# Moving 64 DRAM-to-DRAM table copies from SP's queue in the attention phase to ACT's queue in the next phase, with a second set of loads reordered

## The chip, the cores and the metric

The kernel runs on one core of a Trainium2 chip. The metric is the device time in microseconds of one execution: the median of three runs.

## The reference

Two layers of a hybrid backbone, each run on 1,024 latent tokens and 128 context tokens (1,152 token columns in all, width 1,024). A layer is a modulated RMS norm, one combined input projection `w_in`, three token mixers (a gated long convolution, a differential attention, a pooling mixer), their gates, and one output projection:

```python
h = rms_norm(x, p['norm_g']) * (1.0 + scale) + shift
proj = h @ p['w_in']
hy_u, hy_z, q, k, v, at_z, pl_u, pl_z, mg = jnp.split(proj, cuts, axis=-1)
y_hy = hyena_branch(hy_u, p) * jax.nn.silu(hy_z)
...
out = merged @ p['w_out']
return x + gate * out, kv
```

`shift`, `scale` and `gate` come from `silu(cond) @ w_ada + b_ada`. The long convolution is done by matrix products with constant transform tables.

## The kernel before

Each fp32 product is made of three fp32r products (high part by high part, and the two cross terms), so every weight tile has to be split: ACT rounds it to the high part, POOL subtracts to get the low part, and only then can TensorE (PE) use it.

A layer passes through six phases with a barrier between them: keys and values, `attention`, `mixers_in`, `long_conv`, `branches_out`, `output`. Each engine has its own instruction list in a phase and the lists are tied by semaphores. An engine, SP among them, takes its list strictly in order: an instruction that waits holds up all behind it. SP issues nearly all transfers. ACT issues one kind, the `w_mg` weights in `attention` (L2227).

`long_conv` reads 32 constant matrices (each as a high and a low half, 512 KB) from the scratch tensor `tables` in DRAM. `tables` is filled in `attention`: each of the four heads has steps u = 0 to 9, and in steps 1 to 8 SP issues one DRAM-to-DRAM copy (L2037) ahead of the stores of the gate tiles (L2009). That is 32 copies a layer, 64 in all.

`mixers_in` projects 28 weight tiles of 128 output channels, t = 0 to 27: 12 for the convolution branch (t < 12, `T_PL`), 4 for pooling, 12 gates. What one tile needs, by engine:

- PE: `proj(t)` (L1308), 72 matmuls of 384 columns into three PSUM banks, waits for the low part of tile t.
- ACT, in this order: `high(t + 2)` (L1346) splits the tile after next. It waits for the load of w(t + 2) and for the end of `proj(t)`. Then `evict_hy(t)` (L1355 to L1357) takes the result of `proj(t)` out of PSUM.
- POOL: the low part of tile t + 2 (L1410), right behind `high(t + 2)`.
- DVE, for t < 12: the short convolution (L1439 to L1449) on what `evict_hy(t)` wrote, then `modulation(2t)` and `modulation(2t + 1)` (L1429), which multiply a 512 KB block of `w_ada` with the conditioning and sum it up. They fill DVE's spare time with work for later phases.
- SP, step t of its loop: `load_w(t + 2)` (L1230), then `store_conv(t - 1)` (L1246, L1247, for 4 <= t - 1 < 12), then `load_ada(2t)` and `load_ada(2t + 1)` (L1260). There are 24 blocks of `w_ada` and two buffers for them, so `load_ada(i)` waits until `modulation(i - 2)` is done:

```python
def load_ada(i):
    if i >= 2:
        sp.wait_ge(S["ada"], 2 * (i - 1))
    sp.dma_start(araw[:, i % 2], A["w_ada"][l, i]).then_inc(s_ain[i % 2], 16)
```

Blocks 0 and 1 are loaded ahead of the loop, and so is w(2). w(0) and w(1) were brought in by the phase before.

Of the kernel before, what the change touches and what calls it, by code (L numbers as in the profile page):

```python
# [25 lines left out]
HEADS = 4  # L26
# [109 lines left out]
def build(nc, A, O):  # L136
    with ExitStack() as top:
        def keep(name, shape, dt=F32):
            return top.enter_context(nc.sbuf_tensor(name, shape, dt))

        def scratch(name, shape, dt=F32):
            return nc.dram_tensor(name, shape, dt).ap()

        ps = top.enter_context(nc.psum_tensor("ps", [P, 8, 512], F32))

        par = keep("par", [P, N_PAR])
        mod = keep("mod", [P, 24, 2])
        ident = keep("ident", [P, P])  # L150
        ones = keep("ones", [P, P])

        def pr(name, rows=P):
            a, b = PARS[name]
            return par[0:rows, a:b]

        x_state = scratch("x_state", [DEPTH + 1, P, KD, NT])

        mix = scratch("mix", [7, CT, P, NT])
        qk = scratch("qk", [2, HEADS, P, NT])  # L160
        vrows = scratch("vrows", [9, P, BR])
        gates = scratch("gates", [N_BRANCH * KD, P, NT])
        H_dram = scratch("H_dram", [DEPTH, 2, 8, P, 3, BR])
        Hp_dram = scratch("Hp_dram", [DEPTH, 2, P, 3, BR])
        hinv = scratch("hinv", [DEPTH, 2, P, CT * 2])

        tables = scratch("tables", [32, 2, P, BR])

        with phase(nc, "start") as ph:
            s_in = ph.sem("in")  # L170
            with nc.Block() as block:
                @block.sync
                def _(sp):
                    sp.dma_start(ident[:], A["ident"]).then_inc(s_in, 16)
                    sp.dma_start(ones[:], A["ones"]).then_inc(s_in, 16)
                    sp.wait_ge(s_in, 32)

        modn = keep("modn", [P, 2 * KD, 2])
        cond_kept = scratch("cond_kept", [P, 2, D_MODEL])
        sums = keep("sums", [P, NT // P])  # L180
        filters(nc, A, ps, modn, cond_kept, ident, ones, sums, x_state, H_dram, Hp_dram, hinv)
        with nc.Fori(0, DEPTH) as l, nc.sbuf_tensor("low", [P, CT, NT], F32) as low, \
                nc.sbuf_tensor("aux", [P, 4 * WHY], F32) as aux:
            qraw, kraw = (aux[:, 2 * i * NT:2 * (i + 1) * NT].rearrange("p (c n) -> p c n", c=2) for i in range(2))
            fold = aux[:, 0:2 * CT * FOLD].rearrange("p (a c n) -> p a c n", a=2, c=CT)
            with ExitStack() as hctx:
                def sb(name, shape, dt=F32, ctx=hctx):
                    return ctx.enter_context(nc.sbuf_tensor(name, shape, dt))

                hh = sb("hh", [P, KD, NT], F32R)  # L190
                hl = sb("hl", [P, KD, NT], F32R)
                fraw = sb("w_raw", [P, KD, P])
                fwh = sb("w_high", [P, 2, KD, P], F32R)
                fwl = sb("w_low", [P, 2, KD, P], F32R)
                with ExitStack() as qctx:
                    craw = sb("craw", [P, PAST // P, 2, 2, DH], ctx=qctx)
                    lam = sb("lam", [P, 4], ctx=qctx)
                    gain = sb("gain", [P, 1], ctx=qctx)
                    with nc.sbuf_tensor("w_raw1", [P, KD, P], F32) as raw1:
                        keys_values(nc, A, O, l, ps, par, pr, modn, mod, ident, ones, sums, x_state, hh, hl, low, qraw, kraw,  # L200
                                    craw, (fraw, raw1), fwh, fwl, lam, gain, qk, vrows)
                    attention(nc, A, O, l, ps, pr, ident, ones, qk, vrows, mix, hh, hl, low, qraw, kraw, craw, fraw, fwh,
                              fwl, lam, gain, gates, tables)
                mixers_in(nc, A, l, ps, pr, mod, modn, cond_kept, hh, hl, low, aux, fold, fraw, fwh, fwl, mix)
            long_conv(nc, A, l, ps, ident, low, fold, mix, H_dram, Hp_dram, hinv, tables)
            with ExitStack() as hctx:
                hh = hctx.enter_context(nc.sbuf_tensor("hh2", [P, KD, NT], F32R))
                hl = hctx.enter_context(nc.sbuf_tensor("hl2", [P, KD, NT], F32R))
                merged = hctx.enter_context(nc.sbuf_tensor("merged", [P, KD, NT], F32))
                wo = hctx.enter_context(nc.sbuf_tensor("w_out_raw", [P, 2, KD, P], F32))  # L210
                branches_out(nc, A, l, ps, low, hh, hl, mix, merged, wo, gates)
                output(nc, A, O, l, ps, mod, merged, hh, hl, wo, ones, sums, x_state)
# [969 lines left out]
T_PL, T_Z, T_END = 12, 16, 28  # L1182


def mixers_in(nc, A, l, ps, pr, mod, modn, cond_kept, hh, hl, v, aux, fold, fraw, fwh, fwl, mix):

# [1 line left out]
    with phase(nc, "mixin") as ph:  # L1190
        raw0 = ph.sb("raw0", [P, KD, P])
        u, conv = (aux[:, 2 * i * WHY:2 * (i + 1) * WHY].rearrange("p (b n) -> p b n", b=2) for i in range(2))
# [7 lines left out]
        yin = ph.sb("yin", [P, 2, NT])  # L1200
        zg = ph.sb("zg", [P, 2, NT])
        names = ("cw", "pw", "w0", "w1", "hi", "lo", "mm", "ev", "zero", "used", "st0", "st1", "sh0", "sh1", "pm", "pmm", "pout",
                 "pst0", "pst1", "y0", "y1", "gated", "zst0", "zst1", "dve",
                 "fold", "cond", "ain0", "ain1", "ada", "bada")
        S = {n: ph.sem(n) for n in names}
        s_w, s_st, s_sh, s_pst = (S["w0"], S["w1"]), (S["st0"], S["st1"]), (S["sh0"], S["sh1"]), (S["pst0"], S["pst1"])
# [17 lines left out]
        with nc.Block() as block:  # L1224
            @block.sync
            def _(sp):
# [43 lines left out]
                for t in range(T_END):  # L1270
                    if 3 <= t + 2 < T_END:
                        load_w(t + 2) if t >= 1 else None
                    if t == T_Z - 2:
                        load_y(0)
                        load_y(1)
                    if CT <= t - 1 < T_PL:
                        store_conv(t - 1)
                    for i in (2 * t, 2 * t + 1):
                        if 2 <= i < NA:
                            load_ada(i)  # L1280
                    if 0 <= t - T_PL - 1 < 2:
                        g = t - T_PL - 1
                        sp.wait_ge(S["pm"], g + 1)
                        sp.dma_start(share[:, g], A["share"][g + 2]).then_inc(s_sh[g], 16)
                    if 0 <= t - T_PL - 4 < CT:
                        store_pool(t - T_PL - 4)
                    i = t - T_Z - 1
                    if i >= 0:
                        store_gated(i)
                        if i + 2 < NZ:  # L1290
                            load_y(i + 2)
                store_gated(NZ - 1)
                for b in range(2):
                    sp.wait_ge(s_zst[b], 16 * (NZ // 2))
                    sp.wait_ge(s_st[b], 32 * CT)

            @block.tensor
            def _(pe):
# [40 lines left out]
            def _(act):  # L1339
# [46 lines left out]
                def pool_out_rest(g):  # L1386
                    act.wait_ge(S["pmm"], 2 * g + 2)
                    nc.scalar.activation(pout[:, g % 2, TS:NT], ps[:, 6, 0:TP], ACT.Copy,
                                         scale=pr("pool_scale")[:, g:g + 1]).then_inc(S["pout"], 1)

                high(1)
                for t in range(T_END):
                    if t + 2 < T_END:
                        high(t + 2)
                    if t < T_PL:
                        evict_hy(t)
                    elif t < T_Z:
                        evict_pool(t - T_PL)
                    else:
                        evict_z(t - T_Z)  # L1400
                    if 0 <= t - T_PL - 2 < CT:
                        pool_out(t - T_PL - 2)
                        pool_out_rest(t - T_PL - 2)
# [495 lines left out]


def attention(nc, A, O, l, ps, pr, ident, ones, qk, vrows, mix, hh, hl, low, qraw, kraw, craw, fraw, fwh, fwl,
              lam, gain, gates, tables):

# [4 lines left out]
    UNITS = [(u, u * P, 0, KEYS) for u in range(QT)] + [(QT, TS, KEYS, TP)]  # L1911
    TILES_H = N_BRANCH * KD // HEADS
    NCH = 3 * TILES_H
    N_TAB = 32 // HEADS
    T_BANK, X_BANK, TAIL_BANK = 6, 7, 2
    with phase(nc, "attn") as ph:

# [21 lines left out]
        og, sq, y = (spare[:, 3 * KEYS + i * G * P:3 * KEYS + (i + 1) * G * P] for i in range(3))  # L1939
        names = ("q", "v", "ctr", "kh", "kc", "kl", "kl1", "qh", "ql", "ql1", "cl", "vh", "vl", "nk", "nkst",  # L1940
                 "s", "max", "exp", "w", "tr", "wh", "wl", "pv", "o", "sum", "mean", "rt", "bc", "y",
                 "st", "dve", "fw", "fhi", "flo", "fmm", "fev", "fst0", "fst1", "tab")
        S = {n: ph.sem(n) for n in names}
        s_fst = (S["fst0"], S["fst1"])
        fills = {u: [(a, min(4, n // P - a)) for a in range(0, n // P, 4)] for u, _, _, n in UNITS}
# [38 lines left out]
        with nc.Block() as block:  # L1984
            @block.sync
            def _(sp):
# [36 lines left out]
                def body(h, last):  # L2023
# [9 lines left out]
                    sp.dma_start(O["new_k"][l, :, bass.ds(h * P, P)], nk[:]).then_inc(S["nkst"], 16)  # L2033
                    for u in range(NU + 1):
                        cs = STEP_CHUNKS[u]
                        if 1 <= u < NU:
                            sp.dma_start(tables[N_TAB * h + u - 1], A["dft_conv"][N_TAB * h + u - 1]).then_inc(S["tab"], 16)  # L2037
                        if u == NU:
                            store_y(h, 2)
                            store_gate(h, cs[0])  # L2040
# [17 lines left out]
                for b in range(2):  # L2058
                    sp.wait_ge(s_fst[b], 16 * (NCH * HEADS // 2 + 1))
                sp.wait_ge(S["fw"], 16 * (N_BRANCH * KD + 2))  # L2060
                sp.wait_ge(S["tab"], 16 * N_TAB * HEADS)

            @block.tensor
            def _(pe):
# [867 lines left out]
```

## Time and profile before

| | us |
|---|---|
| median of 3 runs | 3784.7 (3784.32 to 3784.86) |
| the profiled execution, its own time | 3784.86 |
| its span, first to last instruction | 3783.2 |
| `attention`, layer 1, about | 717 to 1264 |
| `mixers_in`, layer 1, about | 1267 to 1632 |
| `mixers_in`, layer 2, about | 2909 to 3294 |

Engine names: PE is TensorE's matmuls, DVE is VectorE, ACT ScalarE, POOL GpSimd, SP SyncE, and a q behind the name (SPq) is the engine's instruction queue. Busy time is an average over phases with different limits, so each phase has to be read by itself. "To landing" is the time from a transfer's issue to its data being there.

### The profile page before, as it was taken

Reading aid. Unit: us, or ns where it says so; the run is one execution under the profiler, and the core shown is the slowest. Engines: PE = TensorE matmul, PEld = TensorE weight load, DVE = VectorE, ACT = ScalarE, POOL = GpSimd, SP = SyncE. Lnnn points to the kernel's source line nnn. Section 1 sums busy time; section 2 is a strip of 40 time slices with the busy share of each in tenths; the row PEclk is TensorE's granted clock in tenths of the full one; section 3 lists DMA queues with packets and bytes.
Section 4 is the critical chain, followed back from the end, with each engine's and each line's share of the span. In section 5 each row is a group of like instructions: output and inputs, shape, how many; then the busy total and the mean of one; then the engine's idle time right before and its main releaser. Section 6 shows DMA issues by size and latency. Waiting matters only on the chain. (4 is left out here: it accounts for less than half of the span.)

```text
span 3783.2 us, 48485 instructions
## 1 busy us (share of the span) xinstructions
PE 3379.1 (89%) x18430; PEld 3132.1 (83%) x18430; DVE 1828.5 (48%) x2323; ACT 1107.9 (29%) x1765; POOL 803.6 (21%) x393
## 2 busy tenths in 40 slices
PE   2788969999999999988898799999999999888889
PEld 1566669798889999976788798888989999866889
DVE  7645533345445474257543231544543762377351
ACT  2343443244334212122112232443443111122111
POOL 3222113112211111222122221221121111112123
PEclk6688989999999999999999899999999999999999
DMA  6444342344333343365443433433423434466434
GB/s 205 148 134 128 122 161 91 115 117 124 95 104 100 130 166 132 126 217 199 163 146 133 153 131 117 119 102 100 129 90 116 155 138 142 158 207 204 147 115 167
DMA packets 210548, 524.36 MB, mean 139 GB/s; under 512 B 36388, under 2 KB 84133, under 8 KB 208966
## 3 DMA queue, kind: packets, MB, share of 16 engines
q1 hardware_dynamic: 203430, 496.28, 39.6%
q10 hardware_dynamic: 6912, 25.17, 2.5%
q8 instruction: 149, 2.44, 0.3%
q14 instruction: 57, 0.47, 0.0%
HBM read 392.69 MB, written 155.73 MB: 145 GB/s over the span
## 5 line engine op out<-in xcount | busy, mean ns | idle before, releaser
L2087 PE MATMUL ps<-hh,w_high 128*128 128x384 f32 x1152 | 414.0, 359 | 5.4 <-ACT attn_fout L2238 4.4
L2087 PE MATMUL ps<-hh,w_low 128*128 128x384 f32 x1152 | 394.4, 342 | 0.0
L2087 PE MATMUL ps<-hl,w_high 128*128 128x384 f32 x1152 | 392.9, 341 | 0.0
L1308 PE MATMUL ps<-hh,w_high 128*128 128x384 f32 x1344 | 310.3, 338 | 7.2 <-PEq L116 7.2
L1308 PE MATMUL ps<-hl,w_high 128*128 128x384 f32 x1344 | 306.5, 335 | 0.0
L1308 PE MATMUL ps<-hh,w_low 128*128 128x384 f32 x1344 | 306.3, 335 | 0.0
L2397 DVE TENSOR_REDUCE attn_nmax<-ps 128x1 f32<-128x1280 f32 x144 | 195.4, 1357 | 149.4 <-PE ps L2110 149.3
L2417 DVE TENSOR_TENSOR attn_wl<-ps,attn_wh 128x512 fp32r<-128x512 f32 (+2 forms) x200 | 117.4, 587 | 290.4 <-ACT attn_wh L2274 290.4
L1308 PEld LDWEIGHTS ps<-hh,w_high 128*128 128x128 f32 x1344 | 239.9, 188 | 11.6 <-POOLq L1407 7.8
L2264 ACT ACTIVATE low<-ps,attn_nmax 128x1280 f32<-128x1280 f32 x144 | 176.4, 1225 | 231.7 <-DVE attn_nmax L2397 231.7
L1308 PEld LDWEIGHTS ps<-hl,w_high 128*128 128x128 f32 x1344 | 240.6, 189 | 0.0
L1308 PEld LDWEIGHTS ps<-hh,w_low 128*128 128x128 f32 x1344 | 240.5, 189 | 0.0
L2087 PEld LDWEIGHTS ps<-hh,w_high 128*128 128x128 f32 x1152 | 222.9, 193 | 11.5 <-ACT attn_fout L2238 9.1
L2087 PEld LDWEIGHTS ps<-hl,w_high 128*128 128x128 f32 x1152 | 222.4, 193 | 0.0
L2087 PEld LDWEIGHTS ps<-hh,w_low 128*128 128x128 f32 x1152 | 221.2, 192 | 0.0
L2334 POOL TENSOR_TENSOR w_low<-w_raw,w_high 128x1024 fp32r<-128x1024 f32 x48 | 119.1, 2480 | 480.2 <-ACT w_high L2231 480.2
L2543 PE MATMUL ps<-hh,branch_wh 128*128 128x384 f32 x576 | 137.5, 347 | 42.1 <-POOL branch_wl L2586 42.1
L1766 POOL TENSOR_TENSOR conv_prod<-conv_prod 128x512 f32<-128x512 f32 x64 | 100.7, 1594 | 314.4 <-DVE conv_prod L1775 314.4
L1485 DVE TENSOR_TENSOR mixin_zg<-mixin_zg,mixin_yin 128x1152 f32<-128x1152 f32 x24 | 55.6, 2317 | 227.3 <-ACT mixin_zg L1374 227.3
L2238 ACT ACTIVATE attn_fout<-ps 128x384 f32<-128x384 f32 x144 | 70.9, 492 | 262.2 <-PE ps L2087 262.2
L2543 PEld LDWEIGHTS ps<-hh,branch_wh 128*128 128x128 f32 x576 | 106.3, 196 | 46.8 <-POOL branch_wl L2586 46.8
L2586 POOL TENSOR_TENSOR branch_wl<-branch_raw,branch_wh 128x512 fp32r<-128x512 f32 x48 | 75.8, 1581 | 319.0 <-ACT branch_wh L2560 319.0
(291 smaller groups left out, 7584.3 us busy)
## 6 DMA issues: line engine op xcount, KB each, us to landing
tables<-in_dft_conv SPq DMA_DIRECT2D x64, 512.0 KB, 4.2
gates<-attn_fout SPq DMA_DIRECT2D x144, 192.0 KB, 2.2
branch_gate<-gates SPq DMA_DIRECT2D x48, 576.0 KB, 4.0
w_raw<-in_w_mg ACTq DMA_DIRECT2D x48, 512.0 KB, 4.1
mixin_grow<-in_w_ada SPq DMA_DIRECT2D x48, 512.0 KB, 3.7
conv_dh<-tables SPq DMA_DIRECT2D x96, 256.0 KB, 2.9
conv_dl<-tables SPq DMA_DIRECT2D x96, 256.0 KB, 3.7
aux<-qk SPq DMA_DIRECT2D x64, 288.0 KB, 6.1
```

The costliest lines, as they stand in the source:

```text
L1308: last = pe.matmul(dst, w[:, b, k, :], x[:, k, cols], start=(k == 0 and n == 0), stop=(k == KD - 1 and n == 2))
L1485: dve.tensor_tensor(zg[:, i % 2], zg[:, i % 2], yin[:, i % 2], ALU.mult).then_inc(S["gated"], 1)
L1766: pool.tensor_tensor(prod[:, p % 2, 2 * b], prod[:, p % 2, 2 * b], prod[:, p % 2, 2 * b + 1], (ALU.subtract, ALU.add)[b]).then_inc(S["gp"], 1)
L2087: last = pe.matmul(ps[:, X_BANK, 0:CH], w[:, j % 2, k, :], x[:, k, (c % 3) * CH:(c % 3 + 1) * CH], start=(k == 0 and n == 0), stop=(k == K ...
L2238: nc.scalar.activation(fout[:, c % 2], ps[:, X_BANK, 0:CH], ACT.Tanh, scale=0.5).then_inc(S["fev"], 1)
L2264: nc.scalar.activation(dst[:, 0:n], flat[:, 1536 * c:1536 * c + n], ACT.Exp, bias=nmax[:, c:c + 1], accum_out=total[:, u % 2, c:c + 1]).th ...
L2334: pool.tensor_tensor(fwl[:, b], fraw[:], fwh[:, b].bitcast(F32), ALU.subtract).then_inc(S["flo"], 1)
L2397: dve.tensor_reduce(nmax[:, c:c + 1], flat[:, 1536 * c:1536 * c + n], AX_X, ALU.max, negate=True).then_inc(S["max"], 1)
L2417: dve.tensor_tensor(weights(wl, u, at, cnt), ps[:, T_BANK, 0:cnt * P].rearrange("p (k c) -> p k c", c=P), weights(wh, u, at, cnt).bitcast( ...
L2543: last = pe.matmul(dst, w[:, b, k, :], x[:, q, cols], start=(k == 0 and n == 0), stop=(k == CT - 1 and n == 2))
L2586: pool.tensor_tensor(wl[:, i % 2], raw[:, i % 2], wh[:, i % 2].bitcast(F32), ALU.subtract).then_inc(S["lo"], 1)
```

## The change

The 32 copies of a layer leave `attention`. They are issued in `mixers_in` by ACT, two behind each eviction of the tiles 0 to 15, with a semaphore `tab` of that phase. In the same phase the loads of `w_ada` change place in SP's loop: step t now issues blocks 2t + 2 and 2t + 3 instead of 2t and 2t + 1, and does so right behind `load_w(t + 2)`, ahead of `load_y` and `store_conv(t - 1)`.

```diff
@@ build
                     attention(nc, A, O, l, ps, pr, ident, ones, qk, vrows, mix, hh, hl, low, qraw, kraw, craw, fraw, fwh,
-                              fwl, lam, gain, gates, tables)
-                mixers_in(nc, A, l, ps, pr, mod, modn, cond_kept, hh, hl, low, aux, fold, fraw, fwh, fwl, mix)
+                              fwl, lam, gain, gates)
+                mixers_in(nc, A, l, ps, pr, mod, modn, cond_kept, hh, hl, low, aux, fold, fraw, fwh, fwl, mix, tables)
@@ mixers_in, SP
                 for t in range(T_END):
                     if 3 <= t + 2 < T_END:
                         load_w(t + 2) if t >= 1 else None
+                    for i in (2 * t + 2, 2 * t + 3):
+                        if i < NA:
+                            load_ada(i)
                     if t == T_Z - 2:
                         load_y(0)
                         load_y(1)
                     if CT <= t - 1 < T_PL:
                         store_conv(t - 1)
-                    for i in (2 * t, 2 * t + 1):
-                        if 2 <= i < NA:
-                            load_ada(i)
...
                     sp.wait_ge(s_st[b], 32 * CT)
+                sp.wait_ge(S["tab"], 16 * 32)
@@ mixers_in, ACT
+                def keep_table(i):
+
+                    for s in (2 * i, 2 * i + 1):
+                        act.dma_start(tables[s], A["dft_conv"][s]).then_inc(S["tab"], 16)
...
                     else:
                         evict_z(t - T_Z)
+                    if t < 16:
+                        keep_table(t)
@@ attention, SP
-                        if 1 <= u < NU:
-                            sp.dma_start(tables[N_TAB * h + u - 1], A["dft_conv"][N_TAB * h + u - 1]).then_inc(S["tab"], 16)
...
-                sp.wait_ge(S["tab"], 16 * N_TAB * HEADS)
```

## Rows read from the trace of the kernel before

**Rows 1.** The page: the span, and PE's busy time.
```profile
span 3783.2 us, 48485 instructions
...
PE 3379.1 (89%) x18430; PEld 3132.1 (83%) x18430; DVE 1828.5 (48%) x2323; ACT 1107.9 (29%) x1765; POOL 803.6 (21%) x393
```

**Rows 2.** Busy time by stretch: attention, mixers_in, attention of layer 2.
```profile
core 0: us, PE busy (x) PEld busy (x) DVE busy (x) ACT busy (x) POOL busy (x), PEclk, DMA share, GB/s
714.00:1250.00 536.00, 501.09 (x3039) 478.09 (x3040) 258.80 (x372) 223.01 (x393) 104.77 (x49) 0.97 0.36 105
1250.00:1632.00 382.00, 371.88 (x2116) 367.14 (x2114) 184.58 (x189) 69.08 (x103) 68.48 (x30) 0.99 0.40 138
...
2380.00:2912.00 532.00, 497.58 (x3062) 473.88 (x3061) 251.03 (x373) 221.21 (x393) 101.12 (x51) 0.99 0.36 107
```

**Rows 3.** A wait of PE in the first attention: us in total, times, longest.
```profile
PE ps L2087 <- ACT attn_fout L2238: 1.6, 3, 0.5
```

**Rows 4.** The page's transfers, and the copies' issue times in ns.
```profile
q1 hardware_dynamic: 203430, 496.28, 39.6%
...
tables<-in_dft_conv SPq DMA_DIRECT2D x64, 512.0 KB, 4.2
...
L2037 SPq DMA_DIRECT2D tables<-in_dft_conv x64: 515/566/2012, 733.5 to 2870.7; - x64
```

**Rows 5.** Timeline of ACT in mixers_in: start, duration.
```profile
1281.38 1.05 ACT L1346 CAST w_high<-mixin_raw 128x1024 fp32r<-128x1024 f32 x1 [13.34 <-PE ps L1308]
...
1283.29 0.28 ACT L1357 COPY aux<-ps 128x128 f32<-128x128 f32 x1
1293.86 1.05 ACT L1346 CAST w_high<-w_raw 128x1024 fp32r<-128x1024 f32 x1 [10.29 <-PE ps L1308]
...
1331.30 1.05 ACT L1346 CAST w_high<-mixin_raw 128x1024 fp32r<-128x1024 f32 x1 [10.30 <-PE ps L1308]
...
1418.65 1.05 ACT L1346 CAST w_high<-w_raw 128x1024 fp32r<-128x1024 f32 x1 [10.30 <-PE ps L1308]
```

**Rows 6.** Timeline of DVE: last instruction of the modulations of tiles 0 and 4.
```profile
1293.55 0.08 DVE L1429 DVE_READ_ACCUMULATOR2_ANT mod<- 128x1 f32 x1
...
1343.35 0.08 DVE L1429 DVE_READ_ACCUMULATOR2_ANT modn<- 128x1 f32 x1
```

**Rows 7.** Timeline of SP in mixers_in.
```profile
1291.15 2.98 SPq L1260 DMA_DIRECT2D mixin_grow<-in_w_ada  x2
1294.31 0.33 SPq L1230 DMA_DIRECT2D mixin_raw<-in_w_mix  x1
...
1338.39 0.35 SPq L1246 DMA_DIRECT2D mix<-aux  x1
1338.78 0.43 SPq L1247 DMA_DIRECT2D mix<-aux  x1
1340.95 3.00 SPq L1260 DMA_DIRECT2D mixin_grow<-in_w_ada  x2
1344.13 0.33 SPq L1230 DMA_DIRECT2D mixin_raw<-in_w_mix  x1
```

**Rows 8.** Timeline of POOL: the low part behind the split at 1281.38.
```profile
1282.51 2.40 POOL L1410 TENSOR_TENSOR w_low<-mixin_raw,w_high 128x1024 fp32r<-128x1024 f32 x1 [12.02 <-ACT w_high L1346]
```

**Rows 9.** Loads of w in mixers_in, 1285 to 1425: issue to landing.
```profile
DMA to landing us min/median/max: 4.1/4.4/5.5
```

**Rows 10.** The output phase: SP, then ACT, then landings of its 512 KB loads.
```profile
2045.28 0.43 SPq L2647 DMA_DIRECT2D out_y<-out_x  x1
2045.90 0.74 SPq L2639 DMA_DIRECT2D w_out_raw<-in_w_out  x1
...
2051.19 1.05 ACT L2665 CAST out_wh<-w_out_raw 128x1024 fp32r<-128x1024 f32 x1 [18.86 <-DMA w_out_raw<-in_w_out]
...
DMA to landing us min/median/max: 5.0/5.3/7.7
```

**Rows 11.** A stretch of branches_out, behind an idle PE of 3.2 us.
```profile
1891.60:1897.60 6.00, 5.98 (x25) 5.98 (x26) 2.44 (x2) 0.00 (x0) 0.00 (x0) 0.72 0.61 226
```

More of the change, by code:

```diff
@@ L1182, with mixers_in @@
 T_PL, T_Z, T_END = 12, 16, 28
-def mixers_in(nc, A, l, ps, pr, mod, modn, cond_kept, hh, hl, v, aux, fold, fraw, fwh, fwl, mix):
+def mixers_in(nc, A, l, ps, pr, mod, modn, cond_kept, hh, hl, v, aux, fold, fraw, fwh, fwl, mix, tables):
     with phase(nc, "mixin") as ph:
@@ L1202, in mixers_in @@
         names = ("cw", "pw", "w0", "w1", "hi", "lo", "mm", "ev", "zero", "used", "st0", "st1", "sh0", "sh1", "pm", "pmm", "pout",
-                 "pst0", "pst1", "y0", "y1", "gated", "zst0", "zst1", "dve",
+                 "pst0", "pst1", "y0", "y1", "gated", "zst0", "zst1", "dve", "tab",
                  "fold", "cond", "ain0", "ain1", "ada", "bada")
@@ L1901, in attention @@
 def attention(nc, A, O, l, ps, pr, ident, ones, qk, vrows, mix, hh, hl, low, qraw, kraw, craw, fraw, fwh, fwl,
-              lam, gain, gates, tables):
+              lam, gain, gates):
     NKEY = KEYS + TP
@@ L1913, in attention @@
     NCH = 3 * TILES_H
-    N_TAB = 32 // HEADS
     T_BANK, X_BANK, TAIL_BANK = 6, 7, 2
@@ L1941, in attention @@
                  "s", "max", "exp", "w", "tr", "wh", "wl", "pv", "o", "sum", "mean", "rt", "bc", "y",
-                 "st", "dve", "fw", "fhi", "flo", "fmm", "fev", "fst0", "fst1", "tab")
+                 "st", "dve", "fw", "fhi", "flo", "fmm", "fev", "fst0", "fst1")
         S = {n: ph.sem(n) for n in names}
```

## The prediction

> **What bounds the kernel now.** I read the page first: the reader is to see that PE is busy for 89% of the span and is the only engine near its limit [rows 1]. Then the busy times by stretch, because the change touches two phases only. PE is busy for 501 of 536 us in `attention` and for 372 of 382 us in `mixers_in` [rows 2]. So neither phase has much to give, and `mixers_in` has nothing: there PE only has to be fed. Third, PE's waits in `attention`, the phase the copies leave: none of them is for a transfer, and the one that could stand behind SP's stores, the wait for ACT's gate output, is 1.6 us [rows 3]. Last, the timelines of SP, ACT and DVE in `mixers_in`, to see how far ahead of its use each load is issued. This is where the order of SP's list counts, and it decides the forecast.
>
> In `mixers_in` the split of tile t + 2 starts when `proj(t)` ends, at 1281.38 for t = 0 and at 1418.65 for t = 11 [rows 5]. I call this moment H(t). Eleven tiles take 137.27 us, 12.48 us each, which is PE's own time. DVE finishes `modulation(2t + 1)`, D(t), at 1293.63, 12.25 us after H(0), and at 1343.43, 12.13 us after H(4) [rows 5, 6]. That is nearly the whole tile.
>
> Now SP. Today, in step t, it waits for `modulation(2t - 1)`, so until D(t - 1), and then issues w(t + 3): at 1294.31, 0.68 us after D(0), goes w(4), whose split is due at H(2) = 1306.3 [rows 5 to 7]. It has 12 us to land and needs 4.1 to 5.5 [rows 9].
>
> **The change part by part.** *Copies out of `attention`.* SP sheds 32 issues a layer of 0.566 us each [rows 4], 18 us of its own time. SP isn't waited for: what is queued behind a copy is a store of a gate tile, and who waits for that store is ACT and then PE, 1.6 us by the row above. I take 0 for this part. The bound is all of PE's idle time in both attentions, 34.9 + 34.4 = 69 us [rows 2]. Of layer 1's 34.9 us the row of rows 3 is the only part that can hang on the copies.
>
> *Copies into ACT's list.* Two issues a tile, at most 2.0 us each [rows 4], behind the last eviction, which ends 2.19 us after H(t) [rows 5]. ACT then idles for 10.3 us until the next split, and that idle time hides them. Without it they would cost 1.1 us a tile. Each copy lands in 4.2 us [rows 4], so both are over about 2.2 + 0.6 + 0.6 + 4.2 = 7.6 us after H(t), and the blocks of `w_ada` go out from 9.8 us on [rows 5, 7]. I take 0.
>
> By the Trainium skill ("Trainium Kernel Development and Optimization", Key Constraints) transfers issued by SP and by ACT run on the same 16 DMA engines and interleave, and another issuer only saves the sequencer's issue time. That speaks against a gain from the move to ACT as such. The sum stays the same with it, and its cost case is the third rival below.
>
> *Blocks of `w_ada` two earlier.* This is the costly part. Step t of SP now waits for `modulation(2t + 1)`, so until D(t), before it can go on to w(t + 3), which stands behind it in SP's list. w(t + 3) is therefore issued at D(t) + 0.68, about H(t) + 12.9, and its split is due at H(t + 1) = H(t) + 12.48. It's late before it is issued. And the lateness feeds itself: ACT's list has the eviction of tile t + 1 behind that split, DVE's convolution and modulations of tile t + 1 wait for the eviction, and SP waits for those modulations before w(t + 4). The loop load, split, eviction, convolution, modulation, load is closed, so what counts is its own length, not PE's:
>
> - w(3) to w(6): 12.25 (split to last modulation) + 0.68 (to the issue of w) + 4.4 (landing, median of rows 9) = 17.33 us a tile, four times: 69.3.
> - w(7): 12.13 + 0.70 + 4.4 = 17.23. The 0.70 is 1343.43 to 1344.13 [rows 6, 7].
> - w(8) to w(13): `store_conv` now stands between the blocks and w. Its two issues take 0.39 and, up to the next issue, about 0.56 more (0.62 from a like store to the load behind it) [rows 7, 10], so w goes out 1.65 us after D. It also queues behind 576 KB of stores and a 512 KB block. The nearest row is the output phase, where a 512 KB load goes out right behind two stores of 576 KB each: ACT starts on it 5.29 us after the issue, median landing 5.3 [rows 10]. 12.13 + 1.65 + 5.3 = 19.08, six times: 114.5.
>
> From H(0) to H(11) that is 69.3 + 17.2 + 114.5 = 201.0 us in place of 137.3: 63.8 us later.
>
> What is late next: from t = 11 on there are no blocks left to wait for, and w(14) is issued right behind w(13). `proj(13)` starts when the low part is there, 1.13 + 2.40 = 3.53 us after H(11) by the POOL row [rows 5, 8], and ends 12.48 us later, 16.1 us after H(11) with the handover. Today it ends 2 x 12.48 = 24.96 us after H(11), because PE is a tile behind the splits. So 8.9 us come back. PE then has no more late loads: w(15) has some 8 us of room, and the pooling tiles leave DVE idle enough to catch up.
>
> One term is added. PE now idles for about 5 us before `proj(13)`. Behind a shorter idle, 3.2 us, the granted clock was 0.72 over 6 us [rows 11], a mix of 2.4 and 1.2 GHz, which loses 6 x 0.28 = 1.7 us. It is paid once a layer. In the loop itself it is hidden: PE needs 12.5 + 1.7 us of 17 to 19.
>
> A layer: 63.8 - 8.9 + 1.7 = 56.6 us. Two layers: 113 us. The profiled execution took 3784.9 us in all, of which 3783.2 is the span, and it is the slowest of the three runs, 0.2 above the median, so nothing needs converting: 3784.9 + 113 = **3898 us, 3.0% slower**.
>
> Bounds of the unknown terms. Landing of w without stores: 4.1 to 5.5 [rows 9]. With stores: from 4.1, as if they did not count, to 7.7, the longest in the output phase [rows 10]. All at the low end and without the clock term: 2 x (5 x 0.3 + 6 x 1.2 + 1.7) = 21 us less, 3877. All at the high end: 2 x (5 x 1.1 + 6 x 2.4) = 40 us more, 3938. Medians over eleven tiles won't sit at either end.
>
> **The rivals.**
>
> *Faster.* The copies did hold up `attention`, through gate stores that landed late behind them. For it: a copy shares the queue with the stores. Against: PE waited for that output for 1.6 us only. It decides for a faster kernel only if `attention` gives back more than the 113 us, and all of PE's idle time there is 69. For a gain SP would also have to get past its late loads, and then at most 69 come off: 3716 us as a floor. 3 in 100.
>
> *No change.* The loads of w aren't held up, because some wait I count as blocking is already satisfied, and PE stays fed as now. It turns on D(t): were the modulations done 5 us earlier in the tile, w would land in time. DVE's rows say they aren't. 3785 us. 3 in 100.
>
> *More contention.* The copies are still moving when the blocks and w go out, and each w waits for two copies more. Queue 1 moved 496 MB in 39.6% of the span, 331 GB/s while moving [rows 1, 4], so two 512 KB copies are 3.2 us. Eleven tiles, two layers: 70 us more, 3968. It needs copies that last over 10 us in place of 4.2. 5 in 100.
>
> *PE falls to half speed and stays there.* By the rule of "TensorE: Matmul & The Clock Gate" in the Trainium skill (The HAM clock gate) idleness throttles PE and activity releases it. The trace agrees: 0.72 behind the idle, and 0.99 over `mixers_in`, where PE hardly idles [rows 2, 11]. As a mechanism here: PE idles 3 to 5 us in each tile of the loop, and if the clock did not recover within a tile, a tile would take 24.96 us at 1.2 GHz and PE would set the pace again. Twelve tiles a layer at 12.48 us more each is 150 us, twice: 4085 us. Rows 11 speak against it: the loss there was 1.7 us of a longer run of matmuls, and a PE that is always late is always busy. 3 in 100.
>
> **How the numbers follow.** The forecast has 86 in 100. Its own spread, from the landings, is most of 3880 to 3925, and this is also the range for 8 in 10, since the rivals together hold 14. A difference under 0.2% (8 us) can't be told from none. Slower: 86 + 5 + 3 = 94. Same 3, faster 3.
>
> **What would show it.** In the profile after: `w_high` L1346 waits for the load of `w_raw` and `mixin_raw` from in_w_mix, about eleven times a layer, in place of PE. The splits of the first twelve tiles stand 17.3, then 19.1 us apart. PE idles 3 to 5 us before tiles 5 to 13 and its share in `mixers_in` falls to near 0.85. The length of `attention` is unchanged within 2 us, and so is `long_conv`. It is wrong if the splits stay 12.48 us apart, if `attention` is over 5 us shorter, or if the granted clock is at half for whole tiles.

## The result, and the profile after

| | before | after |
|---|---|---|
| median, us | 3784.8 (4 runs) | 3904.5 (4 runs, 3897.8 to 3906.9) |
| ratio | | 1.031, 95% interval 1.0293 to 1.0328 |
| profiled execution, us | 3784.86 | 3909.5 |
| its span, us | 3783.2 | 3907.8 |

The change makes the kernel 3.1% slower. The forecast was 3898, in a range of 3880 to 3925.

Busy time by stretch of the kernel after, with the columns of [rows 2]: `attention`, the eleven tiles from the split at 1283 to the one at 1487, and six microseconds behind an idle of PE.

```profile
714.00:1250.00 536.00, 500.60 (x3034) 477.36 (x3035) 261.27 (x372) 223.37 (x394) 106.68 (x49) 0.97 0.26 74
...
1283.00:1487.00 204.00, 164.65 (x864) 161.45 (x862) 105.61 (x125) 24.06 (x44) 25.90 (x11) 0.90 0.47 162
...
1490.70:1496.70 6.00, 5.96 (x23) 5.97 (x24) 5.93 (x4) 1.39 (x4) 2.49 (x1) 0.64 0.58 218
```

`attention` kept PE as busy as before (500.6 us of 536, 501.1 in [rows 2]), while its DMA traffic fell from 105 to 74 GB/s. From the first gate output to the first split of `mixers_in` it took 541.4 us in layer 1 and 538.8 in layer 2, against 542.1 and 536.3 before: the copies' going gave nothing. In the eleven tiles PE is busy for 165 of 204 us.

Waits of the kernel after, 1250 to 1700, ACT's first and then PE's (us in total, times, longest):

```profile
ACT w_high L1347 <- DMA w_raw<-in_w_mix: 98.7, 6, 18.0
ACT w_high L1347 <- DMA mixin_raw<-in_w_mix: 82.0, 6, 17.1
...
PE ps L1309 <- POOL w_low L1418: 43.1, 10, 6.5
```

The split (L1347 here, L1346 before) waited for PE alone in [rows 5]. Now it waits for a load twelve times in this layer (eleven times for 14.8 to 18.0 us, the twelfth for 0.5), and PE waits for the low part of the weights ten times, 43 us.

ACT's timeline in the kernel after, a few of the splits, and the copies' issues:

```profile
1283.02 1.05 ACT L1347 CAST w_high<-mixin_raw 128x1024 fp32r<-128x1024 f32 x1 [14.29 <-PE ps L1309]
1283.17 1.23 ACTq L1395 DMA_DIRECT2D tables<-in_dft_conv  x2
...
1300.51 1.05 ACT L1347 CAST w_high<-w_raw 128x1024 fp32r<-128x1024 f32 x1 [15.30 <-DMA w_raw<-in_w_mix]
...
1370.41 1.05 ACT L1347 CAST w_high<-w_raw 128x1024 fp32r<-128x1024 f32 x1 [14.76 <-DMA w_raw<-in_w_mix]
...
1389.67 1.05 ACT L1347 CAST w_high<-mixin_raw 128x1024 fp32r<-128x1024 f32 x1 [17.08 <-DMA mixin_raw<-in_w_mix]
...
1487.21 1.05 ACT L1347 CAST w_high<-w_raw 128x1024 fp32r<-128x1024 f32 x1 [17.97 <-DMA w_raw<-in_w_mix]
...
1505.56 1.05 ACT L1347 CAST w_high<-w_raw 128x1024 fp32r<-128x1024 f32 x1 [13.46 <-PE ps L1309]
```

H(0), H(11) and the end of `proj(13)` in layer 2:

```profile
2986.29 1.05 ACT L1347 CAST w_high<-mixin_raw 128x1024 fp32r<-128x1024 f32 x1 [13.31 <-PE ps L1309]
...
3191.60 1.05 ACT L1347 CAST w_high<-w_raw 128x1024 fp32r<-128x1024 f32 x1 [18.11 <-DMA w_raw<-in_w_mix]
...
3209.43 1.06 ACT L1347 CAST w_high<-w_raw 128x1024 fp32r<-128x1024 f32 x1 [12.95 <-PE ps L1309]
```

In layer 1, H(0) is 1283.02 and H(11) 1487.21: 204.2 us for the eleven tiles that took 137.3 before. The first five are 17.5 us apart on average ((1370.41 - 1283.02) / 5), the last six 19.5. The end of `proj(13)`, at 1505.56, is 222.5 us after H(0), against 162.2 before (13 tiles of 12.48). That makes 60.3 us more in layer 1. In layer 2 it is 223.1 us against 162.2, 60.9 more. Together they are 121 of the 124.6 us by which the span grew.

SP's timeline in the kernel after, one step without stores and one with:

```profile
1292.78 2.98 SPq L1260 DMA_DIRECT2D mixin_grow<-in_w_ada  x2
1295.94 0.33 SPq L1230 DMA_DIRECT2D w_raw<-in_w_mix  x1
...
1379.99 2.98 SPq L1260 DMA_DIRECT2D mixin_grow<-in_w_ada  x2
1383.01 0.43 SPq L1246 DMA_DIRECT2D mix<-aux  x1
1383.49 0.43 SPq L1247 DMA_DIRECT2D mix<-aux  x1
1384.10 1.24 SPq L1230 DMA_DIRECT2D mixin_raw<-in_w_mix  x1
```

The last modulation of tile 0, and the first convolution behind a late split, on DVE:

```profile
1295.18 0.08 DVE L1437 DVE_READ_ACCUMULATOR2_ANT mod<- 128x1 f32 x1
...
1302.73 1.91 DVE L1447 TENSOR_SCALAR aux<-aux,mixin_cw 128x1154 f32<-128x1154 f32 x1 [7.47 <-ACT aux L1358]
```

The modulation ends at 1295.26. The first w of the loop is issued 12.92 us after H(0), later than the 12.48 us in which PE ends the next tile. Its split starts 4.57 us behind the issue, at 1300.51, and DVE's next convolution waits until the eviction behind that split is done. With the stores in between, the issue at 1384.10 is followed by the split at 1389.67, 5.57 us later.

### The profile page after: what moved, and what is told of

It is laid out like the page before. It is cut to its first block and busy times, and to the rows that moved or that the text cites. A ratio compares the mean times of both kernels' runs of the same rounds, so it can differ in the third digit from the quotient of the medians.

```text
span 3907.8 us, 48339 instructions
## 1 busy us (share of the span) xinstructions
PE 3423.0 (88%) x18430; PEld 3170.0 (81%) x18430; DVE 1835.4 (47%) x2323; ACT 1109.0 (28%) x1765; POOL 805.0 (21%) x393
## 5 line engine op out<-in xcount | busy, mean ns | idle before, releaser
L2090 PE MATMUL ps<-hh,w_high 128*128 128x384 f32 x1152 | 414.6, 360 | 5.5 <-ACT attn_fout L2241 4.4
L1309 PE MATMUL ps<-hh,w_high 128*128 128x384 f32 x1344 | 326.5, 352 | 91.0 <-POOL w_low L1418 83.8
L2090 PE MATMUL ps<-hh,w_low 128*128 128x384 f32 x1152 | 395.0, 343 | 0.0
L2090 PE MATMUL ps<-hl,w_high 128*128 128x384 f32 x1152 | 393.6, 342 | 0.0
L1309 PEld LDWEIGHTS ps<-hh,w_high 128*128 128x128 f32 x1344 | 250.2, 197 | 101.8 <-POOL w_low L1418 90.2
L1309 PE MATMUL ps<-hl,w_high 128*128 128x384 f32 x1344 | 318.2, 346 | 0.0
L1309 PE MATMUL ps<-hh,w_low 128*128 128x384 f32 x1344 | 315.7, 343 | 0.0
L1309 PEld LDWEIGHTS ps<-hl,w_high 128*128 128x128 f32 x1344 | 251.9, 197 | 0.0
L1309 PEld LDWEIGHTS ps<-hh,w_low 128*128 128x128 f32 x1344 | 250.2, 196 | 0.0
L2090 PEld LDWEIGHTS ps<-hh,w_high 128*128 128x128 f32 x1152 | 222.7, 193 | 11.7 <-ACT attn_fout L2241 9.2
L2090 PEld LDWEIGHTS ps<-hl,w_high 128*128 128x128 f32 x1152 | 223.0, 194 | 0.0
L2090 PEld LDWEIGHTS ps<-hh,w_low 128*128 128x128 f32 x1152 | 221.8, 193 | 0.0
L1447 DVE TENSOR_SCALAR aux<-aux,mixin_cw 128x1154 f32<-128x1154 f32 x24 | 44.8, 1868 | 216.3 <-ACT aux L1358 216.3
```

The costliest lines, as they stand in the source:

```text
L1309: last = pe.matmul(dst, w[:, b, k, :], x[:, k, cols], start=(k == 0 and n == 0), stop=(k == KD - 1 and n == 2))
L1447: chain(dve.tensor_scalar(dst, u[:, b, 1:1 + n], taps[:, 1:2], taps[:, 3:4], ALU.mult, ALU.add))
L2090: last = pe.matmul(ps[:, X_BANK, 0:CH], w[:, j % 2, k, :], x[:, k, (c % 3) * CH:(c % 3 + 1) * CH], start=(k == 0 and n == 0), stop=(k == K ...
```

## Experiments

Each kernel was timed beside the kernel before on the same chip. The ratios are to that kernel.

**The two halves of the change.** In the first kernel the copies move and the blocks keep their order:

```diff
-                    for i in (2 * t + 2, 2 * t + 3):
-                        if i < NA:
-                            load_ada(i)
...
                         store_conv(t - 1)
+                    for i in (2 * t, 2 * t + 1):
+                        if 2 <= i < NA:
+                            load_ada(i)
```

> Only the copies move to ACT's list; the blocks of w_ada are loaded in the old order. My theory (the order of SP's loads alone costs the time, the copies cost and give nothing): 3785 us, within 0.2%, splits 12.48 us apart. Rival, the copies in mixers_in get in the way of w: above 3795, and the split waits for loads. Rival, attention had been held up by the copies: below 3777, attention shorter by 4 us or more a layer.

Measured: 3783.5 us, ratio 1.0003 (0.9994 to 1.0012), splits 12.48 us apart. Every split from H(0) on waits for PE, none for a load (ACT's waits, 1264 to 1560):

```profile
ACT w_high L1347 <- PE ps L1309: 212.5, 22, 13.4
```

Within 0.1%, the copies cost nothing in `mixers_in` and their absence gives nothing in `attention`.

The second kernel is the kernel before with the blocks in the new order:

```diff
                         load_w(t + 2) if t >= 1 else None
+                    for i in (2 * t + 2, 2 * t + 3):
+                        if i < NA:
+                            load_ada(i)
...
-                    for i in (2 * t, 2 * t + 1):
-                        if 2 <= i < NA:
-                            load_ada(i)
```

> Only the blocks of w_ada are loaded two earlier; the copies stay in attention on SP. My theory: the whole loss is here, 3897 to 3906 us, splits 17.4 us apart for the first five and 19.4 for the next six, as in the changed kernel. Rival, the copies add to the landings of w: clearly less than the changed kernel, by 10 us or more. Rival, the move of the copies is the cause: 3785.

Measured: 3905.8 us, ratio 1.0335 (1.0321 to 1.0348), splits 17.2 and 19.4 us apart in layer 1. Its waits over the same window:

```profile
ACT w_high L1346 <- DMA w_raw<-in_w_mix: 96.7, 6, 18.2
```

The whole loss is in these lines. With the copies out of `mixers_in` the eleven tiles are 2.2 and 1.4 us shorter in the traces than in the changed kernel, but the median is not.

**Where w stands in SP's list.** The changed kernel with w ahead of the blocks:

```diff
-                    if 3 <= t + 2 < T_END:
-                        load_w(t + 2) if t >= 1 else None
+                    if t + 3 < T_END:
+                        load_w(t + 3)
                     for i in (2 * t + 2, 2 * t + 3):
```

> The changed kernel, but w(t+3) is issued ahead of the blocks 2t+2 and 2t+3 in SP's step t, in place of behind them. My theory (w stands behind a wait in SP's list): the blocks can be two earlier at no cost, 3785 us, splits 12.48 us apart. Rival, the blocks themselves cost because they and the copies crowd the DMA engines: stays above 3850.

Measured: 3812.1 us, ratio 1.0087 (1.0074 to 1.0101). Three quarters of the loss are gone, but neither forecast holds. DVE's waits in this kernel, 1330 to 1480, show what was left:

```profile
DVE aux L1447 <- DMA mix<-aux: 39.3, 6, 9.3
```

Two of the convolutions behind that wait, from DVE's timeline in the same kernel:

```profile
1381.11 0.88 DVE L1447 TENSOR_SCALAR aux<-aux,mixin_cw 128x1154 f32<-128x1154 f32 x1 [5.86 <-DMA mix<-aux]
1398.11 0.88 DVE L1447 TENSOR_SCALAR aux<-aux,mixin_cw 128x1154 f32<-128x1154 f32 x1 [5.96 <-DMA mix<-aux]
```

There is a second loop. From tile 6 on the convolution of tile t reuses the buffer of tile t - 2, so it waits for `store_conv(t - 2)`, and that store also stands behind the blocks in SP's list: store, convolution, modulations, blocks, store. DVE's six convolutions are 17 us apart, and from H(8) on the splits fall behind again. In the changed kernel the longer loop through w (19.5 us a tile) hides this one.

**Opening the loop at ACT.** The changed kernel with the eviction ahead of the split:

```diff
-                    if t + 2 < T_END:
-                        high(t + 2)
                     if t < T_PL:
                         evict_hy(t)
...
                         evict_z(t - T_Z)
+                    if t + 2 < T_END:
+                        high(t + 2)
                     if t < 16:
                         keep_table(t)
```

> The changed kernel with ACT's two steps swapped: evict the result of tile t first, then split tile t+2. w is still issued late (about 12 us after the end of proj(t)) and lands 16 to 18 us after it, but the late split no longer holds up the eviction, so the modulations and the next load don't slip: the loop is open. PE needs the low part only 25 us after that moment, 3.5 us behind the split. My theory (the feedback is what costs, not the late load as such): PE stays fed, 3785 us within 0.3%, though ACT still waits for loads. Rival, each late load costs by itself: above 3850.

Measured: 3837.7 us, ratio 1.0148 (1.0135 to 1.0161). Under the 3850 of the rival, above what I expected, and for the same reason: DVE waits for the store six times, 38.2 us. The two kernels under "Both loops opened" open both loops at once.

**Less distance.** The changed kernel with the blocks one earlier, not two: `(2 * t + 1, 2 * t + 2)` in place of `(2 * t + 2, 2 * t + 3)`, without block 1.

> The changed kernel, with the blocks one earlier in place of two (step t issues 2t+1 and 2t+2). SP then waits for the first modulation of the tile only, which ends 9.7 us after the split, in place of the second at 12.25. The loop is 9.7 + 0.7 + 4.4 = 14.8 us for five tiles and 9.6 + 1.65 + 5.3 = 16.5 for six: 173 us from H(0) to H(11) against 137, less 9 us that come back, plus 1.7 for the clock, twice. My theory: about 3841 us (3830 to 3852). If the late loads cost a fixed amount each instead of by the length of the loop: as the changed kernel, about 3904.

Measured: 3856.3 us, ratio 1.0193 (1.0169 to 1.0218), 15 over the forecast and 48 below the changed kernel. In layer 1 the first two tiles without stores are 14.6 us apart, near the 14.8 worked out, the next ones up to 15.8. The six with stores take 17.8 in place of 16.5, because w lands late: its split starts 5.7 to 7.5 us behind its issue, where I took 5.3. Landings of w in this kernel, 1380 to 1480:

```profile
DMA to landing us min/median/max: 3.7/7.3/8.4
```

The 8.4 is w(14), issued 2.9 us behind w(13) with a block and a store between them. Here the next block goes out about 1.3 us behind each w of the loop. That is the difference to the changed kernel's landings, and I put the later landing down to it; no run takes this block alone away. What the run does show is that the price follows the loop's length: at a fixed price for each late load it would have stayed near 3904.

**The stores.** The changed kernel with `store_conv(t - 1)` ahead of the blocks:

```diff
+                    if CT <= t - 1 < T_PL:
+                        store_conv(t - 1)
                     for i in (2 * t + 2, 2 * t + 3):
                         if i < NA:
                             load_ada(i)
```

(and its old place empty).

> The changed kernel, with store_conv(t-1) issued ahead of the blocks in SP's step instead of between the blocks and the next w. My theory (the stores lengthen the loop by 2 us a tile for six tiles a layer): splits 17.4 us apart for all eleven, about 3880 us, 24 less than the changed kernel. Rival, the longer tiles 6 to 11 come from something else (the copies, DVE): no change, 3904.

Measured: 3893.0 us, ratio 1.0286 (1.0264 to 1.0309): 11.5 less than the changed kernel, half of the 24. The six tiles are 18.2 us apart and not 17.4. The store is now issued right behind w and moves beside it: w still lands in 5.4 us (median, 1380 to 1480) against 4.7 in this kernel's tiles without a store (1290 to 1370). Of the 19.5 us a tile 1.2 went: 0.95 is the issue time of the two stores, 11.4 us over twelve tiles, and 0.2 is landing.

**The copies in the way.** The changed kernel with the copies issued by SP, ahead of `load_w`:

```diff
+                    if t >= 1:
+                        for s in (2 * t - 2, 2 * t - 1):
+                            if s < 32:
+                                sp.dma_start(tables[s], A["dft_conv"][s]).then_inc(S["tab"], 16)
                     if 3 <= t + 2 < T_END:
                         load_w(t + 2) if t >= 1 else None
```

> The changed kernel, with the two copies of a tile issued by SP right ahead of load_w instead of by ACT. It measures what the copies cost when they are in w's way (the third rival's price). From the issue time (0.57 us each) and from 331 GB/s while moving (1.6 us each): w lands 4.3 us later, eleven tiles, two layers, 95 us on top: about 4000. If transfers side by side cost nothing but their issue: 3904 + 26 = 3930.

Measured: 3978.6 us, ratio 1.0521 (1.0498 to 1.0545), 74 over the changed kernel. A tile is 3.1 us longer. In the five without stores that is two issues (1.2 us) and a landing of 6.5 us in place of 4.5; in the six with stores the issues take 1.9 us and the landing rises from 5.6 to 6.7. It is less than the 4.3 us of the forecast, issue time and moving time added, and far more than the issue alone.

**Both loops opened, two ways.** First the kernel with w ahead of the blocks, and the store ahead of them too:

```diff
                     if t + 3 < T_END:
                         load_w(t + 3)
+                    if CT <= t - 1 < T_PL:
+                        store_conv(t - 1)
                     for i in (2 * t + 2, 2 * t + 3):
```

> w first and the store of the convolution ahead of the blocks: SP's step is w(t+3), store_conv(t-1), then the blocks 2t+2 and 2t+3. In the run with w first alone a second loop was left: DVE's convolution of tile t waits for store_conv(t-2), which stood behind the same blocks. Theory of two loops: with both transfers ahead of the wait nothing is late, 3784 us, within 0.2% of the kernel before, DVE waits for no store. Rival, two blocks earlier cost something by themselves: 3800 or more.

Measured: 3782.6 us, ratio 1.0000 (0.9989 to 1.0012). The splits are 12.48 us apart and wait for PE again, and DVE waits for no store (ACT's wait, 1262 to 1480):

```profile
ACT w_high L1347 <- PE ps L1309: 163.4, 16, 13.3
```

Blocks two earlier and copies in ACT's list, and no loss at all.

Second, eviction ahead of the split and the store ahead of the blocks, with w left behind them. This joins the edits of two kernels above.

> Eviction ahead of the split, and the store ahead of the blocks; w stays behind the blocks and is issued about 12 us late, as in the changed kernel. Theory: the load loop is open through ACT's order and the store loop through SP's, so PE stays fed although nearly every w lands after the end of the tile before: 3785 us within 0.3%, ACT still waits for loads. Rival, late loads cost by themselves: 3830 or more.

Measured: 3782.6 us, ratio 1.0002 (0.9991 to 1.0014). ACT's waits in this kernel, 1264 to 1480, and PE's only wait in the same stretch:

```profile
ACT w_high L1347 <- DMA w_raw<-in_w_mix: 27.8, 6, 6.1
ACT w_high L1347 <- DMA mixin_raw<-in_w_mix: 24.3, 5, 5.6
...
PE ps L1309 <- PEq L116: 5.0, 1, 5.0
```

An eviction and the late split behind it, from ACT's timeline in this kernel:

```profile
1344.42 0.29 ACT L1358 COPY aux<-ps 128x128 f32<-128x128 f32 x1
1349.17 1.06 ACT L1347 CAST w_high<-w_raw 128x1024 fp32r<-128x1024 f32 x1 [4.47 <-DMA w_raw<-in_w_mix]
```

This is the run that tells most. Eleven loads of the layer are as late as ever, each split waits 3.8 to 6.1 us for its w, and nothing is lost: the eviction is out before the wait, and PE waited at the barrier only. There is room for such a wait. PE needs the low part a tile (12.48 us) after the split is due and gets it 3.53 us behind the split, so a split may start about 9 us late. Here, with the eviction ahead of it, it starts 5.0 to 7.3 us late. Within that room a late load costs only when something it holds up is needed for the next load.

**PE's work cut by a third.** The changed kernel with `(fwh, hh)` left out of the products of the tiles t < 12.

> The changed kernel, with one of the three products (high by high) left out of the first twelve tiles of mixers_in, a third of PE's work there: 24 matmuls less a tile, 4.16 us, 100 us over both layers. Theory (the loop over load, split, eviction, convolution and modulation sets the pace): the splits stay 17.4 and 19.4 us apart, and only the first tile of a layer gets shorter, so 8 us less than the changed kernel, about 3896. Rival, PE's own time is part of the pace: 3850 or less.

Measured: 3891.2 us, ratio 1.0289 (1.0269 to 1.0309), 13 less than the changed kernel. ACT's first and twelfth split of the loop in this kernel:

```profile
1275.94 1.05 ACT L1347 CAST w_high<-mixin_raw 128x1024 fp32r<-128x1024 f32 x1 [9.18 <-PE ps L1309]
...
1478.44 1.04 ACT L1347 CAST w_high<-w_raw 128x1024 fp32r<-128x1024 f32 x1 [18.12 <-DMA w_raw<-in_w_mix]
```

202.5 us from H(0) to H(11), against 204.2 with all of PE's work. The granted clock over these tiles was 0.81 (0.90 in the changed kernel), and that did not lengthen them either. Of 100 us of matmuls removed, 13 come off the time, some 9 of them in the first tile of each layer, ahead of H(0).

None of these kernels beats the kernel before, and by the rows none should: PE has hardly any idle time in `mixers_in` to give back (busy for 372 of 382 us).

## Why the forecast held, and where its steps did not

- *Copies out of `attention`: 0.* Held: 1.0003 for the copies alone. The bound of 69 us was never touched. The length of `attention` in layer 2 moved by 2.4 us, a little over the 2 us I had allowed. That says nothing of the copies: in the kernel with the new order alone, which keeps them in `attention`, it is 541.9 us.
- *Copies into ACT's list: 0.* Held, but they don't go out where I put them. I had them behind the eviction, 2.2 us after the split starts. The row at 1283.17 shows the issue 0.15 us after the split began. Nothing hung on it. The rule I weighed there ("Trainium Kernel Development and Optimization", Key Constraints, in the Trainium skill) is that transfers of SP and ACT interleave on the same DMA engines. The runs agree with it: moved to ACT the copies cost nothing, being clear of w in time, and issued by SP right ahead of w they cost 3.1 us a tile, of which 1.2 is issue time and 2.0 a later landing in the tiles without stores.
- *Blocks two earlier: 63.8 us a layer from H(0) to H(11).* The mechanism held, shown by opening the loop at two places (w's place in SP's list, the order in ACT's) and by PE's cut. The sizes: 201.0 us worked out, 204.2 and 205.3 measured. The term that was short is the landing of w. With stores I took 5.3 and the median was 5.6, 6.5 for w(13), behind which w(14) and another store go out at once. Without stores 4.4 became 4.5, with single loads at 5.0 and 5.8. Together 3 to 4 us a layer.
- *What comes back: 8.9 us, less 1.7 for the clock.* `proj(13)` ended 18.35 and 17.83 us after H(11), against 24.96 before. So 6.6 and 7.1 us came back, where I had 7.2. In layer 1 the granted clock behind the 5.6 us idle was 0.64 over 6 us, a mix of its two levels, 2.4 and 1.2 GHz, and a loss of 2.2 us, not 1.7. In layer 2 it was 0.73, the 1.6 us or so that I had. "TensorE: Matmul & The Clock Gate" in the Trainium skill (The HAM clock gate) says idleness throttles and activity releases: the trace agrees, 0.64 there and 0.90 over the eleven tiles.
- *PE inside the loop: idle 3 to 5 us a tile, 1.7 us lost to the clock.* Hidden, as I said, but not in these sizes. PE's waits were 1.1 to 6.5 us, and the matmuls of one tile of 12.48 us took up to 15. That left 2.1 us of idle in a tile of 17.3 us, less room than I thought. PE's share of `mixers_in` fell to 0.88 (390.7 us busy of 442) and not to 0.85: the slower matmuls count as busy time.
- *The sum.* 113 us forecast, 120 measured between the medians. In the profiled run the two layers' tiles run 8 us over the forecast. Of these, 7.5 lie between H(0) and H(11), 6.6 of them in the times from w's issue to its split, and the rest is the clock of layer 1.
- *The rivals.* "No change" rested on w not being held up, and the kernel after shows it held up in all eleven tiles. "More contention" had the price about right (70 us worked out, 74 measured with the copies put in the way), partly by luck: I had 3.2 us a tile for the moving of two copies, and the 3.1 measured are 1.2 to 1.9 us of issue time and 1.1 to 2.0 of landing. It doesn't apply here, as the copies were clear of w. "Half speed" didn't come: the tiles' granted clock was 0.90 on average. "Faster" fell with the first experiment.
- *What the prediction did not have* is the second loop, through the store and the convolution. It costs nothing in the changed kernel, where the loop through w is longer, so the forecast lost nothing by it. But my first two repairs were forecast at 3785 and came out at 3812 and 3838. Three more forecasts were off in size: the blocks one earlier (3841 against 3856), the stores ahead (3880 against 3893) and the copies ahead of w (4000 against 3979). Each time the landing of w was not what I had worked out from rows with other transfers in flight.

## What to carry to other kernels

When a load that may wait is moved up in an in-order issue list, ask what stands behind it and when that wait ends: here a block of spare-time work was put ahead of the weights that feed TensorE, and with that wait over, the weights were issued 0.4 us after they were due and landed 4.5 us later still. Follow the late transfer round: if what it holds up leads back to the wait it stands behind, the loop's own length sets the pace (17.5 to 19.5 us against 12.5), and if it doesn't, even a load that is late each time costs nothing, as long as the lateness (5 to 7 us here) fits in the room its user has (about 9). Before a repair is trusted, look for a second loop behind the first one: here a store shared the same place in the list.

## What the runs showed of the hardware

- A transfer in ACT's list, behind three eviction instructions, was issued 0.15 us after the start of the split ahead of them (1283.17 against 1283.02), not when they were done. The last of the three ended at 1285.20.
- A 512 KB load lands in 4.5 us (median) with one 512 KB block just ahead of it, in 5.6 with 576 KB of stores between them, in 5.4 with the stores right behind it instead, and in 5.6 to 7.5 with the stores ahead and another block issued 1.3 us behind it.
- PE idle for 5.6 us: granted clock 0.64 over the next 6 us. With waits of 1.1 to 6.5 us between tiles of 17 to 20 us it was 0.90 over the eleven tiles, and 0.81 when PE had a third less work in them.
